# Feed-forward of a two-layer trunk: block 1 begins with its three products without forms, and the last down chunk is rounded ahead of ScalarE's moves

### What is the reference?

```python
D_MODEL = 1024
D_FF = 4 * D_MODEL

def swiglu_ffn(x, w_gate, w_up, w_down):
    return (jax.nn.silu(x @ w_gate) * (x @ w_up)) @ w_down

# each layer, with the token mixer GLA (layer 0) or gMLP-SGU (layer 1)
h = swiglu_ffn(rms_norm(x, norm_pre[i, 0]), ffn_w_gate[i, 0], ffn_w_up[i, 0], ffn_w_down[i, 0])
x = x + 0.5 * rms_norm(h, norm_post[i, 0])
...
h = swiglu_ffn(rms_norm(x, norm_pre[i, 2]), ffn_w_gate[i, 1], ffn_w_up[i, 1], ffn_w_down[i, 1])
x = x + 0.5 * rms_norm(h, norm_post[i, 2])
```

### What does the change do?

In block 1 of each feed-forward the order of steps is P1, P2, X2, P6, P7, P5, P4, P3, Y2 instead of P1, P2, P6, X2, P7 and so on. P2 goes to bank 1 and X2 to bank 0, where the head's results had been, so that P1, P2 and X2 need no form; form 2 is waited for at P6, all five forms at P5. Form 4 is turned in bank 7. ScalarE and VectorE take their roundings, splits, holds and gate sums of block 1 in another order, the slots of the chunks are permuted, and GpSimd starts the forms after all transposes of x. In block 7 ScalarE issues half of the moves of tile 0 too (8 of 16), SyncE the other half, and ScalarE rounds the last down chunk (DOWN + 3) before the second eight moves, for tiles 1 and 2, instead of behind them.

```diff
--- before.py
+++ after.py
@@ -71,7 +71,8 @@
     P1, P2, P6, X2, P7, P5, P4, P3, Y2 = range(1, STEPS + 1)
 
     def step_at(f, c, step):
-        return STEPS * ((FC - 1) * f + c - 1) + step
+        place = {P6: X2, X2: P6}.get(step, step) if c == 1 else step
+        return STEPS * ((FC - 1) * f + c - 1) + place
 
     def sum_at(f, c, which):
         return 4 * ((FC - 1) * f + c - 1) + (S_COL, S_ALL, S_FOUR, S_ROW).index(which) + 1
@@ -349,6 +350,7 @@
             return [z_of(b, t)[:, half(h)] for t in range(NT) for h in range(2)]
 
         FORM_IN = 3, 2, 0, 1, 5
+        FORM_BANKS = 6, 7, 6, 7, 7
 
         def form_parts(i):
             if i == FORMS - 1:
@@ -404,9 +406,12 @@
                     early, late = (first, fourth) if c % 2 else (fourth, first)
                     inner, outer = (2, 4) if c % 2 else (4, 2)
                     at = n0 + block_chunk(c, B11)
-                    slot_of[at:at + 9] = early, second, third, late, third, early, second, third, early
+                    if c == 1:
+                        slot_of[at:at + 9] = early, second, third, late, second, early, third, second, early
+                    else:
+                        slot_of[at:at + 9] = early, third, second, late, second, early, third, second, early
                     raw_of[at:at + 9] = 0, 1, 0, inner, 0, 1, 3, outer, inner
-                slot_of[n0 + down_chunk(FB - 2)], slot_of[n0 + down_chunk(FB - 1)] = fourth, second
+                slot_of[n0 + down_chunk(FB - 2)], slot_of[n0 + down_chunk(FB - 1)] = fourth, third
                 raw_of[n0 + down_chunk(FB - 2)], raw_of[n0 + down_chunk(FB - 1)] = 0, 1
                 assert FC % 2 == 0
         slot_before = [max((m for m in range(n) if slot_of[m] == slot_of[n]), default=None) for n in range(len(slot_of))]
@@ -545,7 +550,7 @@
                             load_down(2 * c)
                             load_down(2 * c + 1)
                             load_gains(b)
-                            move(c, 0, 1, moved_in)
+                            move(c, 0, 1, moved_in, range(2))
                             move(c, 1, NT, last_in, range(2))
                 if kind == "gla":
                     j = layer // 2
@@ -660,7 +665,7 @@
                     act.wait_ge(f_mm, FORMS * (f - 1) + i + 1)
                 if i == FORMS - 1:
                     act.wait_ge(head_mm, head_at(b, 1, 1))
-                src = form_rows(b)[FORM_IN[i]] if b == 0 else banks[6 + i % 2][:, :].rearrange("p (k c) -> p k c", c=P)
+                src = form_rows(b)[FORM_IN[i]] if b == 0 else banks[FORM_BANKS[i]][:, :].rearrange("p (k c) -> p k c", c=P)
                 act.activation(form_parts(i)[0], src, ACT.Copy).then_inc(f_hi, 1)
 
             def head_out(b, blk, t):
@@ -786,34 +791,48 @@
                         at = n0 + block_chunk(c, B11)
                         round_chunk(at + S_COL)
                         hold(c, 1, banks[6], P1, held_p1)
-                        silu_of_sum(c)
-                        hold(c, 2, banks[6], P6, held_u2)
-                        round_chunk(at + S_ROW)
                         if c == 1:
+                            round_chunk(at + S_ROW)
+                            hold(c, 2, banks[6], P6, held_u2)
+                            round_chunk(at + S_FOUR)
+                            hold(c, 3, banks[6], P7, held_u3)
+                            round_chunk(at + B22)
+                            silu_of_sum(c)
+                            silu(c, 2, X2, banks[0])
                             act.wait_ge(f_lo, FORMS * (f + 1))
                             hi_h(0)
-                        round_chunk(at + S_FOUR)
-                        silu(c, 2, X2, banks[7])
-                        round_chunk(at + B22)
-                        hold(c, 3, banks[6], P7, held_u3)
+                        else:
+                            silu_of_sum(c)
+                            hold(c, 2, banks[6], P6, held_u2)
+                            round_chunk(at + S_ROW)
+                            round_chunk(at + S_FOUR)
+                            silu(c, 2, X2, banks[7])
+                            round_chunk(at + B22)
+                            hold(c, 3, banks[6], P7, held_u3)
                         round_chunk(at + DOWN)
                         silu(c, 1, P4, banks[6])
                         round_chunk(at + DOWN + 1)
-                        round_chunk(at + DOWN + 2)
                         if c < FC - 1:
+                            round_chunk(at + DOWN + 2)
                             round_chunk(at + DOWN + 3)
                             round_chunk(at + DOWN + 4)
                             hi_h(c)
                         else:
+                            last = ALL * f + NT * c
+                            act.wait_ge(rows_turned, last + 1)
+                            act.wait_ge(h_lo, last)
+                            for q in range(2, 4):
+                                for r in range(4):
+                                    act.dma_start(moved[32 * q:32 * q + 32, 0:1, r * P:(r + 1) * P],
+                                                  turned[32 * r:32 * r + 32, 0:1, q * P:(q + 1) * P]).then_inc(moved_in[q], 16)
+                            round_chunk(at + DOWN + 2)
                             hi_h(c, 0, 1)
-                            last = ALL * f + NT * c
+                            round_chunk(at + DOWN + 3)
                             act.wait_ge(rows_turned, last + NT)
-                            act.wait_ge(h_lo, last)
                             for q in range(2, 4):
                                 for r in range(4):
                                     act.dma_start(moved[32 * q:32 * q + 32, 1:NT, r * P:(r + 1) * P],
                                                   turned[32 * r:32 * r + 32, 1:NT, q * P:(q + 1) * P]).then_inc(last_in[q], 16)
-                            round_chunk(at + DOWN + 3)
                             hi_h(c, 1, NT)
                 if kind == "gla":
                     head_out(b, 1, 2)
@@ -1154,10 +1173,10 @@
                     split_chunk(5)
                     sum_blocks(0, 1, S_COL)
                     sum_blocks(0, 1, S_ALL)
-                    for i in range(4):
+                    for i in range(3):
                         lo_form(0, i)
+                    split_chunk(n0 + block_chunk(1, S_ALL))
                     head_out(0, 1, 1)
-                    lo_form(0, 4)
                     return
                 if plan[b][0] == "sgu":
                     head_out(b, 0, 0)
@@ -1194,7 +1213,7 @@
                         dve.wait_ge(step_mm, step_at(f, c, P2))
                         dve.wait_ge(held, held_at(f, c, 1))
                         dve.wait_ge(rows_turned, prod_at(f, c - 1, 0))
-                        dve.tensor_tensor(rows_g[:, 0, :], banks[7][:, :], held_p1, ALU.add).then_inc(g_sum, 1)
+                        dve.tensor_tensor(rows_g[:, 0, :], banks[1 if c == 1 else 7][:, :], held_p1, ALU.add).then_inc(g_sum, 1)
 
                     def up_difference(c, t, step, row):
                         dve.wait_ge(step_mm, step_at(f, c, step))
@@ -1210,19 +1229,32 @@
                                               high.bitcast(F32), ALU.subtract).then_inc(h_lo, 1)
 
                     head_out(b, 1, 2)
-                    split_chunk(n0 + block_chunk(1, S_ALL))
+                    if b > 0:
+                        split_chunk(n0 + block_chunk(1, S_ALL))
                     for c in range(1, FC):
                         at = n0 + block_chunk(c, B11)
-                        split_chunk(at + S_COL)
-                        gate_sum(c)
-                        sum_blocks(b, c, S_FOUR)
-                        sum_blocks(b, c, S_ROW)
-                        split_chunk(at + S_ROW)
                         if c == 1:
+                            sum_blocks(b, c, S_FOUR)
+                            sum_blocks(b, c, S_ROW)
+                            split_chunk(at + S_COL)
+                            if b == 0:
+                                lo_form(b, 3)
+                                lo_form(b, 4)
+                            split_chunk(at + S_ROW)
+                            split_chunk(at + S_FOUR)
+                            gate_sum(c)
+                            split_chunk(at + B22)
+                            up_difference(c, 1, P5, held_u3)
                             lo_h(0)
-                        split_chunk(at + S_FOUR)
-                        split_chunk(at + B22)
-                        up_difference(c, 1, P5, held_u3)
+                        else:
+                            split_chunk(at + S_COL)
+                            gate_sum(c)
+                            sum_blocks(b, c, S_FOUR)
+                            sum_blocks(b, c, S_ROW)
+                            split_chunk(at + S_ROW)
+                            split_chunk(at + S_FOUR)
+                            split_chunk(at + B22)
```

(50 more changed lines are left out.)

### What did one profiled run look like?

How to read it: one execution, slowest core, us unless ns; L and a number is a source line. 1 busy time by engine, 2 the same in 40 slices (tenths; PEclk the granted TensorE clock), 3 DMA queues, 4 the chain that set the end, 5 groups by cost and what they waited for, 6 DMA issues and landing times.

```text
span 2076.2 us, 23939 instructions
## 1 busy us (share of the span) xinstructions
PE 2024.1 (97%) x9412; PEld 1684.8 (81%) x9412; DVE 1479.2 (71%) x1284; ACT 930.4 (45%) x978; POOL 195.4 (9%) x179
## 2 busy tenths in 40 slices
PE   8999999899999999998999999899999999999997
PEld 6888888798778888886788888788999887888886
DVE  7887888536678888866888777565644468887874
ACT  6445544454344554434444444443333344444541
POOL 2000000002220000002000000010544420000000
PEclk9999999999999999999999999999999999999999
DMA  5544553364435454434544444444443334444441
GB/s 202 172 157 139 172 175 124 106 195 153 142 111 183 153 175 164 141 118 128 181 142 145 160 139 155 147 155 154 154 129 125 137 122 156 153 157 137 160 161 50
DMA packets 188614, 307.93 MB, mean 148 GB/s; under 512 B 16419, under 2 KB 88355, under 8 KB 188374
## 3 DMA queue, kind: packets, MB, share of 16 engines
q1 hardware_dynamic: 181926, 291.68, 42.5%
q0 software_dynamic: 4016, 13.67, 2.0%
q10 hardware_dynamic: 2560, 1.05, 0.2%
HBM read 273.31 MB, written 7.86 MB: 135 GB/s over the span
## 4 chain that ended last, share of the span: by engine, by line
PE 84%; DVE 4%; SPq 4%; issue 3%; ACT 2%; DMA 2%; ACTq 1%; POOL 0%; DVEq 0%; POOLq 0%
PE bank L1760 12%; PE bank L1761 12%; PE bank L1762 12%; PE bank L1704 10%; PE bank L1705 10%; PE bank L1706 10%; SPq L508 4%; PE bank L1635 3%; PE bank L1637 3%; PE bank L1636 3%; PE bank L1694 2%; PE bank L1696 2%; PE bank L1695 2%; DVE wlo_sb L968 2%; ACT whi_sb L607 1%
## 5 line engine op out<-in xcount | busy, mean ns | idle before, releaser
L968 DVE TENSOR_TENSOR wlo_sb<-raw_sb,whi_sb 128x2048 fp32r<-128x2048 f32 (+1 forms) x327 | 748.0, 2297 | 357.2 <-ACT whi_sb L607 356.8
L607 ACT ACTIVATE whi_sb<-raw_sb 128x2048 fp32r<-128x2048 f32 (+1 forms) x327 | 620.8, 1909 | 589.4 <-PE bank L1762 216.0
L1704 PE MATMUL bank<-whi_sb,hhi_sb 128*128 128x512 f32 x768 | 303.1, 395 | 26.4 <-DVE wlo_sb L968 22.6
L1760 PE MATMUL bank<-whi_sb,xhi_sb 128*128 128x512 f32 x784 | 306.7, 391 | 12.2 <-DVE xlo_sb L1046 12.2
L1761 PE MATMUL bank<-wlo_sb,xhi_sb 128*128 128x512 f32 x784 | 306.2, 391 | 0.0
L1762 PE MATMUL bank<-whi_sb,xlo_sb 128*128 128x512 f32 x784 | 306.1, 390 | 0.0
L1705 PE MATMUL bank<-wlo_sb,hhi_sb 128*128 128x512 f32 x768 | 301.4, 392 | 0.0
L1706 PE MATMUL bank<-whi_sb,hlo_sb 128*128 128x512 f32 x768 | 301.2, 392 | 0.0
L1704 PEld LDWEIGHTS bank<-whi_sb,hhi_sb 128*128 128x128 f32 x768 | 146.0, 190 | 60.0 <-DVE wlo_sb L968 24.3
L1760 PEld LDWEIGHTS bank<-whi_sb,xhi_sb 128*128 128x128 f32 x784 | 147.9, 189 | 44.6 <-DVE xlo_sb L1046 13.8
L1760 PE MATMUL bank<-whi_sb,fhi_sb 128*128 128x512 f32 x448 | 177.6, 396 | 2.0 <-ACT rows_g_sb L770 1.7
(11 more groups left out here) (217 smaller groups left out, 2730.6 us busy)
## 6 DMA issues: line engine op xcount, KB each, us to landing
raw_sb<-ffn_w_up SPq DMA_DIRECT2D x64, 1024.0 KB, 6.7
raw_sb<-ffn_w_down SPq DMA_DIRECT2D x64, 1024.0 KB, 4.9
raw_sb<-ffn_w_gate SPq DMA_DIRECT2D x62, 1024.0 KB, 5.3
raw_sb<-sgu_w_in SPq DMA_DIRECT2D x24, 1024.0 KB, 5.1
moved_sb<-turned_sb SPq DMA_DIRECT2D x448, 48.0 KB, 1.9
raw_sb<-sgu_w_out SPq DMA_DIRECT2D x12, 1024.0 KB, 4.8
raw_sb<-gla_w_in SPq DMA_DIRECT2D x11, 1024.0 KB, 5.2
raw_sb<-gla_w_out SPq DMA_DIRECT2D x4, 1024.0 KB, 5.0
```

The costliest lines, as they stand in the source:

```text
L607: act.activation(whi[:, slot_of[n], filled(n)], raws[raw_of[n]][:, filled(n)], ACT.Copy).then_inc(w_hi, 1)
L968: dve.tensor_tensor(wlo[:, slot_of[n], filled(n)], raws[raw_of[n]][:, filled(n)], whi[:, slot_of[n], filled(n)].bitcast(F32), ALU.subtract ...
L1704: pe.matmul(out, hi[:, tokens(t)], w_hi_part, start=start, stop=False)
L1760: pe.matmul(out, high, w_hi_part, start=first and k == 0, stop=False, skip_group_check=True)
```

### How fast was the old version?

| what | value |
|---|---|
| median of three runs | 2080.62 us (2077.81 to 2081.47) |
| profiled execution, its own time | 2077.96 us |
| its span | 2076.2 us |
| TensorE (PE) busy | 2024.1 us, 97% |
| VectorE (DVE) busy | 1479.2 us, 71% |
| ScalarE (ACT) busy | 930.4 us, 45% |
| GpSimd (POOL) busy | 195.4 us, 9% |
| mean granted TensorE clock | 0.991 of full |

### What did the forecast say?

The prediction took TensorE to bound the kernel, with only its waits to win back: 29 us in the tail plus 6 in the head, 35 us off 2080.6, gives 2045.6, predicted as 2046 us, range 2037 to 2060.

### What happened to the run time?

Run time went down by 2.4%.

The changed kernel takes 2030.83 us (median of four runs, 2028.74 to 2032.30) against 2080.60 us before: 49.8 us less, a ratio of 0.9762 with a 95% interval of 0.9745 to 0.9779.

What follows compares the result with a forecast made beforehand.

Steps and rivals of the forecast that it cites:

- TensorE's own waits are what can be won: TensorE, 97% busy with its granted clock near full, bounds the kernel, so only its own waits can be won back.
- The tail gives 29 us: End of block 7: last chunk split by 373, needed at about 374; 7 us for each of three tails, 8 for the last.
- The give-back: Tail: ScalarE's later moves land at about 377, squaring starts some 3 us late, next stage's transposes wait 1 to 2 us.
- Block 1 gives a net 8 us, taken as 6: Head: three products without forms cover the missing form; 4.5 + 3 x 1.3, about 8 us, taken as 6.
- The new wait of P7: Block 1: P7 follows P6 in the same bank and waits for ScalarE's copy, about 1.0 to 1.3 us, four times.
- The clock behind the three waits of 2.5 us was taken as full: Head: 2.5 us won in each other feed-forward, a slow clock counted only in the first, beside its 4.8 us.
- The closeness of VectorE's splits to P5 and P3: Block 1: sums of 2.29 us precede VectorE's splits, leaving little to spare; in the opposing case 2 us more exposed each.
- The clock, 7 us in about five waits: TensorE after long waits: seven or eight matmuls take 0.63 to 0.80 us instead of 0.39, 1.5 us per wait.
- The low end of the range, 2037 us: Whole kernel: fastest time in the forecast range of 2037 to 2060 us around 2046 us.

### Why was the prediction right in direction and too small in size?

The cause of the 49.8 us: TensorE bounded the kernel and stood still in two places of each feed-forward, before block 1 (12.2 us in four waits for the last form) and in the tail (22.6 us in four waits for the last down chunk, 3.8 us for the first gated tile), and ran at a lowered clock after six of these twelve waits in the profiled execution. The change removes these waits. With the new tail alone the kernel took 2049.4 us (30.8 us less), with the new block 1 alone 2062.5 us (17.7 us less); the sum, 48.5 us, is the measured gain within its interval. The forecast counted 29 us for the tail and 6 us for block 1, so 11.7 of the missing 14.8 us lie in block 1.

1. *TensorE's own waits are what can be won: right.* Between the two profiles its idle time fell by 36.3 us and its busy time by 9.4 us, the whole difference of 45.7 us.

2. *The tail gives 29 us: right in size.* 30.8 us were measured. The give-back was also as described: ScalarE squares the finished tile late (at 374.02 us in the first tail, 2.4 us after TensorE's last matmul of it), and the transposes of the next stage wait 4.5 us in all three places together. Which of the two edits in the tail would bring the gain had not been asked (point 5).

3. *Block 1 gives a net 8 us, taken as 6: this is the step that failed.* 17.7 us were measured with the new block 1 alone. The removed waits for the form had been read rightly, 4.8 + 3 x 2.5 = 12.3 us. Four things around them were mis-sized. Two waits that the new block 1 removes besides stood in the table of TensorE's waits before, next to the three that the sum used (total us, times, longest us):

```profile
PE bank L1635 <- DVE wlo_sb L968: 2.5, 3, 0.8
PE bank L1760 <- ACT rows_g_sb L770: 1.7, 2, 0.9
```

   - *The new wait of P7, which now follows P6 in the same bank, for ScalarE's copy was charged with 1.0 to 1.3 us four times.* It costs 0.69 us four times, 2.7 us. It also came with the loss of a wait that the sum did not hold: in feed-forward 1 and 2 of the kernel before, P5 had waited 0.89 and 0.80 us for ScalarE. That wait is not a fixed cost: with the new tail alone, and block 1 as before, no such wait shows.
   - *GpSimd's later start was not in the sum.* It is worth 2.8 us by itself (2077.4 us with that one wait moved). In the kernel before, GpSimd's work on the forms ran beside VectorE's normalising and its split of a chunk, which took 6.83 us instead of 3.71 us, and TensorE waited 0.84 us for that chunk in three heads. The slow rows (3.47 and 3.36 us for steps that take 1.42 and 2.29 us elsewhere) stood in the trace before the change.
   - *The clock behind the three waits of 2.5 us was taken as full,* as it is behind the one at 613.75 us, on which the prediction rested. In the six traces of kernels that have these three waits (2.44 to 2.47 us), the matmuls behind 11 of the 18 take 0.63 us. At 1.5 us each that is an estimated 2.7 us for three waits, of which the profile of before shows only one place.
   - *The closeness of VectorE's splits to P5 and P3 was feared and made the sum smaller, 8 to 6 us.* No wait on a split chunk of block 1 shows in the profile after, and one of 0.2 us with the new block 1 alone.

   With the new block 1 alone, TensorE's idle time in the trace is 12.9 us less than before (12.2 + 2.5 + 1.7 us of waits gone, 2.7 us come, 0.8 us grown elsewhere). With the clock behind the first wait, 1.5 us, and the estimated 2.7 us behind the others that makes 17.1 of the 17.7 us. Of these parts only GpSimd's was also changed by itself.

4. *The clock, 7 us in about five waits: right in kind, somewhat small.* It is a cost of its own: the old kernel with matmuls of no use put into its five long waits was 8.4 us faster, although the last chunk came hardly earlier. Between the two profiles TensorE's busy time fell by 9.4 us with the number of matmuls unchanged, most of it by the clock. The sum held a slow clock for the four tails and the first block 1 only; the profile of before has one more place, behind the 2.47 us wait of the last feed-forward. TensorE in three stretches (stretch and its length in us, busy us and matmuls, granted clock, DMA share, GB/s):

```profile
49.90:53.20 3.30, 3.10 (x7) 0.51 0.06 15
53.20:377.00 323.80, 321.01 (x1410) 1.00 0.47 153
...
1718.00:1723.00 5.00, 5.00 (x15) 0.66 0.18 43
```

   Behind the first wait for the form (4.8 us) the granted clock is 0.51, the lower of the two levels (1.2 GHz), then 1.00, the upper one. In the last stretch TensorE is busy throughout and part of it ran at the lower level.

   The Trainium skill, "TensorE: Matmul & The Clock Gate", in "HAM oscillation — how this bites in real kernels", says that a wait for data long enough re-throttles the array, so that the matmuls after it start cold at half rate. The trace agrees: behind the wait of 6.28 us the matmuls take 0.63 us instead of 0.39 and start 0.43 us apart instead of 0.23.

5. *What in the tail brings the gain was not asked, and the obvious reading is wrong.* The wait is named for the last chunk, so rounding that chunk earlier looks like the cure, and the title names only that. That alone brought 12.3 us (2067.9 us): the wait fell from 22.6 to 1.5 us, but tiles 1 and 2 landed no earlier and held up the second tile, the squares and the next stage's transposes. Letting ScalarE issue half of the moves of tile 0, with the chunk still rounded late, brought 21.6 us (2058.5 us). One queue issues a move in 0.67 us (24 in 16.19 us), so 16 moves for tile 0 take nearly 11 us; two queues side by side take 5.3 us for 8 each, and what stands behind them comes earlier. Both together bring 30.8 us, less than the 33.9 us of the parts.

   The Trainium skill, "DMA: Bandwidth & Descriptors", in "Issuing engines are not separate DMA queues", says that starting DMAs from several engines saves only the issuing time, usually small beside the transfer. Here that time is what counts for tile 0, as its copies land in about 2 us (median 1.8) and are sixteen in a row. For tiles 1 and 2 it is not all: in the first tail before, the slowest copy landed 5.3 us after its issue, beside loads of 1 MB weights. Whether those loads delay it was not tried.

6. *The low end of the range, 2037 us, was too high.* It allowed 9 us below the sum, and the head alone was 12 us off.

### What carries over to other kernels?

Price a removed wait with the matmuls after it at their lowered clock and the small waits that the new order makes superfluous, and subtract no fear for which there is no row. Look at every wait of a kind, and in more than one execution, before its clock is taken as full. When an instruction of VectorE takes longer than its kind does elsewhere in the same trace, look for what GpSimd does at that moment: starting GpSimd later may cost nothing. A wait bears the name of what came last, so ask what would come last after it, and where many small copies stand in line, first share out their issuing.

### What did the runs show of the hardware that was not expected?

GpSimd and VectorE slowed each other. A pair of scalar_tensor_tensor instructions with two SBUF inputs took 3.47 us beside GpSimd's work on the forms and 1.42 us without, a split with two SBUF inputs 3.36 against 2.29 us, and GpSimd's addition 3.21 against 1.30 us. The Trainium skill, "GPSIMD Engine Reference", in "1. Specifications", states that GpSimd shares its SBUF interfaces with VectorE, with contention for VectorE instructions that have two SBUF inputs; the run with the moved wait agrees.

A wait of about 2.5 us lowers the clock in some executions and not in others. In the profile of before, the matmuls behind the wait of 2.45 us at 613.75 us stay at 0.39 us, and those behind the wait of 2.47 us at 1717.93 us come to take 0.63 us (TensorE's timeline):

```profile
1717.93 0.50 PE L1760 MATMUL bank<-whi_sb,xhi_sb 128*128 128x512 f32 x1 [2.47 <-DVE xlo_sb L1046]
...
1719.05 0.63 PE L1761 MATMUL bank<-wlo_sb,xhi_sb 128*128 128x512 f32 x1
1719.48 0.63 PE L1762 MATMUL bank<-whi_sb,xlo_sb 128*128 128x512 f32 x1
```

With only GpSimd's start moved it is the other way round: 0.63 us behind the first of these two waits (2.44 us, at 614.28 us) and 0.39 us behind the second (2.47 us, at 1718.48 us). In all the traces together, the clock fell behind 11 of 18 such waits of 2.44 to 2.47 us, and behind all 17 of 4.6 to 6.4 us. It can fall behind shorter ones too: in the kernel after, seven matmuls take 0.63 us behind a wait of 2.11 us at 1316.71 us. What makes the difference was not tried and stays open.
